# Softmax scaling of four attention head pairs: one-source VectorE instructions in place of two-source ones

**Trace summary.** The page is one execution under the profiler, slowest core; times in us unless marked ns, Lnnn a source line. Parts: engine busy times, 40 slices in busy tenths (PEclk is TensorE's granted clock), DMA queues, the critical chain, the costliest instruction groups (busy, mean ns, idle before and its releaser), DMA issues.

```text
span 197.5 us, 4708 instructions
## 1 busy us (share of the span) xinstructions
PE 185.4 (94%) x1898; PEld 170.2 (86%) x1898; DVE 138.3 (70%) x318; ACT 104.0 (53%) x201; POOL 83.3 (42%) x46
## 2 busy tenths in 40 slices
PE   7999778999999989999999999999999999999970
PEld 6898768999999989988989999999999987588850
DVE  0638989563079988989888755838998399837364
ACT  3735445636388879396653125567235548336230
POOL 2037709795969625929056002986000210504000
PEclk9988999999999999999999999999999999999996
DMA  6999999999105650198307500063039368900022
GB/s 203 400 400 407 405 400 407 402 405 410 75 0 179 163 192 0 14 371 363 110 3 230 198 3 3 3 214 107 3 91 413 138 214 228 372 39 0 3 108 106
DMA packets 11527, 38.43 MB, mean 195 GB/s; under 512 B 1393, under 2 KB 1521, under 8 KB 10994
## 3 DMA queue, kind: packets, MB, share of 16 engines
q1 hardware_dynamic: 11362, 37.61, 51.7%
q10 hardware_dynamic: 144, 0.52, 0.7%
HBM read 37.08 MB, written 1.05 MB: 193 GB/s over the span
## 4 chain that ended last, share of the span: by engine, by line
PE 54%; DVE 26%; DMA 8%; ACT 5%; issue 3%; POOL 1%; DVEq 0%; SPq 0%; ACTq 0%; POOLq 0%
PE bank L1339 12%; PE bank L1340 11%; PE bank L1341 11%; DVE cv L951 7%; DMA raw<-in_w_out 5%; DVE accg L1141 5%; PE bank L1350 4%; DVE bank L926 3%; DMA outb<-in_post_norm_w 3%; PE bank L1549 3%; PE bank L1560 3%; PE bank L1537 2%; PE bank L1375 1%; DVE ssq L1003 1%; PE bank L1367 1%
## 5 line engine op out<-in xcount | busy, mean ns | idle before, releaser
L471 POOL TENSOR_TENSOR wlo<-raw,whi 128x1024 fp32r<-128x1024 f32 (+1 forms) x25 | 57.3, 2315 | 65.1 <-ACT whi L544 65.1
L1339 PE MATMUL bank<-hhi,whi 128*128 128x256 f32 x224 | 65.3, 291 | 2.9 <-DVE hlo L895 2.0
L1340 PE MATMUL bank<-hhi,wlo 128*128 128x256 f32 x224 | 63.5, 283 | 0.0
L1341 PE MATMUL bank<-hlo,whi 128*128 128x256 f32 x224 | 63.4, 283 | 0.0
L1339 PEld LDWEIGHTS bank<-hhi,whi 128*128 128x128 f32 x224 | 43.0, 192 | 5.1 <-DVE hlo L895 2.8
L1340 PEld LDWEIGHTS bank<-hhi,wlo 128*128 128x128 f32 x224 | 43.2, 193 | 0.0
L1341 PEld LDWEIGHTS bank<-hlo,whi 128*128 128x128 f32 x224 | 43.0, 192 | 0.0
L544 ACT ACTIVATE whi<-raw 128x1024 fp32r<-128x1024 f32 (+1 forms) x33 | 33.0, 1026 | 11.0 <-PE bank L1341 7.5
L951 DVE SCALAR_TENSOR_TENSOR cv<-bank,convh,cv 128x255 f32<-128x255 f32 (+2 forms) x36 | 17.0, 480 | 8.6 <-ACT cv L608 7.6
L926 DVE SCALAR_TENSOR_TENSOR bank<-ada,sml,bank 128x512 f32<-128x512 f32 (+1 forms) x24 | 16.5, 687 | 0.7
L485 POOL TENSOR_TENSOR rot<-rot,cst 128x512 f32<-128x512 f32 x4 | 4.4, 1090 | 22.3 <-DVE rot L1081 20.3
(11 more groups left out here) (203 smaller groups left out, 358.6 us busy)
## 6 DMA issues: line engine op xcount, KB each, us to landing
raw<-in_w_rest SPq DMA_DIRECT2D x20, 512.0 KB, 4.8
ada<-in_ada SPq DMA_DIRECT2D x12, 512.0 KB, 8.8
ada<-in_gate_w SPq DMA_DIRECT2D x4, 1024.0 KB, 8.0
raw<-in_w_out SPq DMA_DIRECT2D x8, 512.0 KB, 5.9
ada<-in_ada SPq DMA_DIRECT2D x8, 256.0 KB, 6.0
raw<-in_w_qkv SPq DMA_DIRECT2D x5, 384.0 KB, 7.8
qkvs<-in_w_qkv SPq DMA_DIRECT2D x4, 384.0 KB, 9.4
cv<-in_w_qkv SPq DMA_DIRECT2D x4, 384.0 KB, 13.7
```

What stands on the lines that cost most here:

```text
L471: pool.tensor_tensor(split_u(wlo, n), raw_u(n), split_u(whi, n).bitcast(F32), ALU.subtract).then_inc(lo_done, 1)
L1339: pe.matmul(out, a[0][ia], b[0][ib], start=start, stop=False, skip_group_check=skip)
L1340: pe.matmul(out, a[1][ia], b[0][ib], start=False, stop=False, skip_group_check=skip)
L1341: return pe.matmul(out, a[0][ia], b[1][ib], start=False, stop=stop, skip_group_check=skip)
```

**Old kernel.**

- time, median of 3 (range): 199.65 us (198.88 to 200.05)
- profiled execution: time, span: 199.65 us, 197.5 us
- mean granted TensorE clock: 0.983
- TensorE products, weight loads: 185.4 us busy (94%), 170.2 us (86%)
- VectorE: 138.3 us (70%)
- ScalarE: 104.0 us (53%)
- GpSimd: 83.3 us (42%)

**Task.**

```
h = rmsnorm(x, pre_norm_w) * (1 + scale) + shift
mq, mk, mv, mg, dq, dk, dv, dz, db, da = split(h @ w_in)
# attention, head dim 64, S = 256: own block only
s = einsum('hqd,hkd->hqk', q, k) * 64 ** -0.5
s = where(k_pos <= q_pos, s, -1e30)
p = softmax(s)
o_moba = einsum('hqk,hkd->hqd', p, v) * silu(mg)
...
o_dn = rmsnorm(gated_delta_rule(dq, dk, dv, g, beta)) * silu(dz)
y = concat([o_moba, o_dn]) @ w_out
out = x + gate * rmsnorm(y, post_norm_w)
```

**Modification.** The bias of the exponentials is made by `tensor_scalar` with an immediate, where a `scalar_tensor_tensor` also multiplied by a tile of ones. The reciprocals go to columns 72 to 87 of `stat` in SBUF. The two multiplications of a pair, each of both heads by a broadcast PSUM operand, become four, each of one head and one query tile by a column of `stat`.

```diff
-                dve.scalar_tensor_tensor(stat[:, 16 + 4 * m:20 + 4 * m], stat[:, 4 * m:4 * m + 4], -(AD ** -0.5), ones[:, 0:4],
-                                         ALU.mult, ALU.mult).then_inc(nmax_done, 1)
+                dve.tensor_scalar(stat[:, 16 + 4 * m:20 + 4 * m], stat[:, 4 * m:4 * m + 4], -(AD ** -0.5), None, ALU.mult).then_inc(nmax_done, 1)
 
             def normalise(m):
                 dve.wait_ge(p_done, 4 * (m + 1))
-                inv = bank[ATT[1]][:, 384:388]
-                link(dve.reciprocal(inv, stat[:, 32 + 4 * m:36 + 4 * m]))
-                inv = inv.rearrange("p (e t) -> p e t", e=2)
-                for qt in range(NT):
-                    o, w = qt * P, (qt + 1) * P
-                    ins = dve.tensor_tensor(pr[:, :, o:o + w], pr[:, :, o:o + w], inv[:, :, qt:qt + 1].to_broadcast([P, 2, w]), ALU.mult)
+                link(dve.reciprocal(stat[:, 72 + 4 * m:76 + 4 * m], stat[:, 32 + 4 * m:36 + 4 * m]))
+                for e in range(2):
+                    for qt in range(NT):
+                        o, w, i = qt * P, (qt + 1) * P, 72 + 4 * m + 2 * e + qt
+                        ins = dve.tensor_scalar(pr[:, e, o:o + w], pr[:, e, o:o + w], stat[:, i:i + 1], None, ALU.mult)
                 ins.then_inc(pn_done, 1)
```

**After the run.** The kernel now needs 0.7% more time.

The changed kernel takes 200.72 us (median of 9, 200.38 to 201.51) against 199.65 us (median of 9, 198.86 to 200.05). The ratio is 1.007, with a 95% interval of 1.0046 to 1.0095: slower by about 0.007 x 199.65 = 1.4 us, with an interval of 0.9 to 1.9 us; the medians lie 1.07 us apart. The profiled execution, at 201.38 us, has a span of 199.2 us, where it was 197.5.

The account below looks back on a forecast made before the run. The prediction took TensorE to bound the kernel where the change acts: its waits capped the gain at 0.8 us, the likely share was near zero, and pair savings lay off the path, giving 199.7 us, range 198.9 to 201.3 us.

Parts of the forecast that it names:

- likeliest case: Whole kernel: no measurable change, 199.7 us; chance of staying within 0.5% 0.54.
- rival: Third pair: GpSimd's instruction gets in between the four multiplications, TensorE stands about 1.5 us, time 201.1 us; slower chance 0.32.
- TensorE's waits cap the gain: Between 90 and 175 us TensorE waits only 0.5 + 0.3 us, so gain at most 0.8 us, likely near zero.
- The bias instruction free of its long times: Four bias instructions before the exponentials: if the new form escapes the long times, about 1.2 us leaves VectorE.
- The multiplications of a pair at 0.6 to 1.0 us: Softmax of each pair: four new multiplications take 0.6 to 1.0 us against 1.02, saving at most 0.4 us off the path.
- The first multiplication's wait of 0.31 us: Third pair: the new multiplications wait 0.31 us from 133.65 for the GpSimd instruction already running.
- GpSimd waits, VectorE goes on, slack covers it: Third pair, GpSimd's next instruction at 134.42 us: if the multiplications only make GpSimd wait, slack covers it.

**Why the forecast of no change was wrong in its likeliest case, and right in its rival.**

**The main cause.** In the third of the four head pairs, the last of four one-source multiplications started 0.01 us behind a GpSimd instruction of 2.39 us and stood until it ended: 2.53 us, where 0.35 is usual. The transposes that need it came 1.40 us later, TensorE waited 1.2 us at the softmax where it had not waited before, and the kernel, which TensorE bounds, became slower by about 1.4 us (ratio 1.007, 1.0046 to 1.0095). In the kernel before, VectorE stood behind the same GpSimd instruction for 2.50 us, but in the subtraction `olo`, for which the profile shows no engine waiting. With that one GpSimd instruction held until the multiplications were done, and all of the change in place, the time was 199.64 us, against 199.55 us of the kernel before on the same chip.

**TensorE's waits cap the gain: right.** The prediction capped the gain at 0.8 us, since TensorE waited for other engines no longer than that, and took a gain near zero as likely. Nothing came back as time. With the third pair alone in its old form, the other three pairs and the new bias gave 199.42 us, a ratio of 0.9984 whose interval (0.9963 to 1.0006) holds 1.

**The bias instruction free of its long times: wrong.** The prediction put 1.2 us of VectorE time on the condition that the new form escapes GpSimd. It does not: its four executions took 169 to 735 ns after, against 162 to 726 before, and ScalarE's waits for it add up to 10.5 us, 10.1 before. Its three long executions after end 0.02 to 0.03 us behind the end of a GpSimd instruction. The old form read two SBUF tiles, the new one reads one, and both stand behind GpSimd.

**The multiplications of a pair at 0.6 to 1.0 us: just above the range.** The prediction scaled the time of one long instruction of the new form and added four starts. Away from GpSimd four take 1.01 us, the two of before took 1.02. Each of 128 columns takes about 0.28 us and each of 256 about 0.35, so twice the columns add only 0.07 us. By these rows most of each is the cost of a start, and two more starts ate the faster pace.

**The first multiplication's wait of 0.31 us: right in kind, oversized.** The prediction let the first of the third pair's multiplications stand until the GpSimd instruction that was already running ended. It took 0.41 us where such an instruction takes 0.28, so it lost 0.13 us. That may have decided the rest: had it not waited, the fourth would have started near 134.61 - 0.13 = 134.48 us, 0.12 us ahead of GpSimd at 134.60 (an estimate from the recorded starts). No run shows which engine would then have come first.

**GpSimd waits, VectorE goes on, slack covers it: this step failed.** The prediction took as likeliest that, where the new multiplications meet GpSimd's next instruction, GpSimd would be the one to wait, for no change and 199.7 us. It gave the rival, in which GpSimd's instruction gets in between the four, a time of 201.1 us, and slower by over 0.5% a chance of 0.32. The rival came about. GpSimd's instruction got in between the third and the fourth, by 0.01 us in the recorded starts, and got in again by 0.02 us with the reciprocals in PSUM, though the third had not ended (134.41 + 0.27 = 134.68 us) when the fourth was recorded as started (134.61 us). So instructions back to back did not keep GpSimd out; whether one long instruction would have, no run here shows. Elsewhere GpSimd is the one that takes longer: in the trace after, one of its instructions of this size took 2.73 us where about 2.4 is usual; it started at 77.71 us, 0.25 us behind a two-source VectorE addition in SBUF (L1085). The price was close: the transposes came 1.4 us later, for which the prediction had 1.5. The likeliest value was 1.0 us too low, and 200.72 us lies inside the range of 198.9 to 201.3 us because that range also took in the rival. Which engine came first hung on hundredths of a microsecond, and the rows of the kernel before do not settle it.

**What made the collision.** Not the number of instructions: four two-source multiplications with their factor in PSUM ran beside GpSimd in 0.28 to 0.41 us each, at 199.39 us. Not the place of the reciprocals: one-source multiplications that take their column from PSUM lost the same 1.2 us of TensorE at the softmax, at 200.95 us. It is the one-source form that reads and writes its data in SBUF. That form is not alone in this: the two-source `olo`, with both inputs in SBUF, took 2.50 us behind GpSimd in the kernel before, where 0.42 is its shortest. A two-source multiplication with its factor in SBUF was not run.

By the Trainium skill, "SBUF — State Buffer", section "Who interferes with whom", a `tensor_scalar` can enter a two-port mode in which it and a GpSimd instruction exclude each other for a whole instruction, and the second to start blocks; a VectorE instruction with at most one SBUF input outside those modes does not contend. The traces agree: 2.53 us for the fourth one-source multiplication behind GpSimd's start, 0.29 us for a two-source one, with its other operand in PSUM, that started while GpSimd's instruction ran. The same section says that two SBUF inputs contend with a GpSimd instruction that reads SBUF. The traces agree here too: the old bias instruction took 162 ns at its shortest and 726 at its longest, `olo` 0.42 us and 2.64.

**What to carry to other kernels.**

Before a two-source VectorE instruction with an operand in PSUM is replaced by a one-source one from SBUF to SBUF, look in the timeline for GpSimd instructions around every place where it will stand, and take what is left of the GpSimd instruction (up to 2.4 us here), not the length of the VectorE one, as the price of a meeting. A run of short instructions can lose to GpSimd at each of its starts, so compare the time of the last start, with any earlier wait added, against the start of the next GpSimd instruction. A wait that costs nothing in one instruction (2.50 us in `olo`) can cost time (1.4 us here) when it moves to one that the bounding engine needs. If the form is wanted, a wait on GpSimd for the result can restore the time (199.64 us here), where GpSimd has slack.

**What was not expected of the hardware.**

A one-source multiplication of 4 columns waits for GpSimd as one of 256 does: the bias took up to 735 ns where 169 is its shortest. And a meeting costs the later one the whole rest of the other instruction even when their recorded starts lie 0.01 us apart: 2.53 us against 0.35.
